# Even mixer's input projections: seven half-size products in place of eight, with the guest sums kept beside them

## The chip, the cores and the metric

The kernel is one program in fp32 on one core of a Trainium2 chip. The metric is device time in microseconds (us) of the whole program. TensorE (PE in the profile) multiplies, VectorE (DVE), ScalarE (ACT) and GpSimd (POOL) do the rest, and SyncE (SP) and ScalarE issue the DMAs. PSUM, where products land, is used here as six banks of 128 x 512 fp32 and a pair of banks kept aside.

## What is computed

Two transformer-like blocks of two layers each, on 256 latent and 256 context tokens of width 1024. The change lies in the first layer of the second block, the "even mixer", whose input projection is one product of 512 tokens with a 1024 x 3072 weight, cut into six parts of 512 columns:

```python
def even_mixer(h_lat, h_ctx, w_in, conv_w, q_g, k_g, rpb, w_out, need_ctx):
    def query_side(p):
        gb, gc, u, q = jnp.split(p, [CONV_CH, 2 * CONV_CH, 3 * CONV_CH], -1)
        y_conv = gb * dwconv3(gc * u, conv_w)
        return y_conv, rms_norm_2(split_heads(q, NA_HEADS), q_g)
    def kv_side(p):
        k, v = jnp.split(p, 2, -1)
        return rms_norm_2(split_heads(k, NA_HEADS), k_g), split_heads(v, NA_HEADS)
    p_lat = h_lat @ w_in
    ...
    p_ctx = h_ctx @ (w_in if need_ctx else w_in[:, EV_Q:])
```

The names in the kernel are q, k, b (gb), c (gc), u and v. Attention follows, then the output product.

Beside this, the kernel computes the modulation vectors of later layers ("ada" columns), as 128 x 1024 multiply-and-accumulate operations on VectorE. A stage carries a part of them as its "guest".

## The kernel before

The program is a list of stages. In each, every engine runs its own list of instructions in order, and semaphores tie the lists together. A stage with `joined = True` has no barrier ahead of it; `Attention` is not joined, so at its start TensorE, ScalarE and VectorE each drain and wait for the other two.

**Stage order around the change.** `Down` (the second dense product of the layer before, with its norm at the end), `EvenProject`, `Attention`, `Residual`, `HiddenSwiglu`. `Norm` writes the modulated activations `uT` (8 tiles of 128 features x 512 tokens), one tile at a time: VectorE scales a tile (L912) and modulates its context half (L743), ScalarE its latent half (L738). Before these products TensorE runs `keep_clock` (L777), eight matmul records that write to a bank nobody reads.

**`EvenProject` before.** Its order is q (4 tiles of 128 features), then k with the sums of squares of q's heads between its tiles ("sum" 0 to 3), then b with "sum" 4 to 7 (k's heads), then c with seven "flip" products for the attention's bias, then u, then v. [...] q's four tiles are run side by side, feature tile by feature tile, as `uT` arrives (`first_features`, L989); k, b, c and u go through L973, v through L997. A head sum needs a square (`head_square`, L2350, ScalarE), one small product (`head_sum`, L2356), a root (`rstd_act`, L756 and L757, ScalarE) and a scaling (`head_scale`, L2362, VectorE). q and k leave their banks by VectorE (L2448), b and c by ScalarE (L2434), u by VectorE straight into the short convolution (L2468 to L2476), v by both.

**The guest.** 24 items, each one DMA of 512 KB by ScalarE's queue (L672) into one of three rooms, and two sums on VectorE (L707), side 0 and side 1, each 128 x 1024. Side 0 multiplies by a row in the spare bank pair, which ScalarE copies there once (L688); side 1 by a row in SBUF. The load of item n+3 waits on ScalarE until both sums of item n are done, since it overwrites its room. Everything behind it on ScalarE waits too.

```python
for i, (kind, j) in enumerate(self.order):
    self.guest.loads(act, i - 1)
    if kind == "sum":
        rstd_act(act, B, ch, j, i, TOK, 64, RMS_EPS)
```

**Weights.** SP streams blocks of 1024 x 512 (2 MB) through four slots; a block is loaded once the block four places before it is used up.

**Seven for eight.** Class `Seven`, used by the other dense stages, computes a product of two 2x2-blocked matrices with seven half-size products ("11", "12", "S1", "22", "S2", "S4", "S3") in place of eight. GpSimd makes sums of weight blocks in the slot (L1172, L1173: eight operations a block of weights), VectorE four sums of token blocks once a stage (L1137), and each product has its own step of adding into the output (L1200 to L1214 on VectorE, L1189 on ScalarE for "11"). A product is 16 matmul records of 256 columns (L1159).

## Time and profile before

| what | value |
|---|---|
| median of 3 runs | 2692.83 us (2692.0 to 2696.75) |
| the profiled execution's own time | 2689.7 us |
| its span (first to last instruction) | 2687.7 us |
| mean granted TensorE clock | 0.989 of full speed |
| PE busy | 2578.5 us, 96% of the span |
| DVE, ACT, POOL busy | 54%, 21%, 23% |
| DMA | 446.71 MB, mean 166 GB/s |

The profile is read from the chain of work that ended last to the stretch of the change, then engine by engine within that stretch. Times in the timeline are from the span's start. The stage of the change lies between 1398 and 1576 us.

### The profile page before, as it was taken

Reading aid. Unit: us, or ns where it says so; the run is one execution under the profiler, and the core shown is the slowest. Engines: PE = TensorE matmul, PEld = TensorE weight load, DVE = VectorE, ACT = ScalarE, POOL = GpSimd, SP = SyncE. Lnnn points to the kernel's source line nnn. Section 1 sums busy time; section 2 is a strip of 40 time slices with the busy share of each in tenths; the row PEclk is TensorE's granted clock in tenths of the full one; section 3 lists DMA queues with packets and bytes.
Section 4 is the critical chain, followed back from the end, with each engine's and each line's share of the span. In section 5 each row is a group of like instructions: output and inputs, shape, how many; then the busy total and the mean of one; then the engine's idle time right before and its main releaser. Section 6 shows DMA issues by size and latency. Waiting matters only on the chain.

```text
span 2687.7 us, 38578 instructions
## 1 busy us (share of the span) xinstructions
PE 2578.5 (96%) x15598; PEld 1863.5 (69%) x15598; DVE 1449.7 (54%) x2762; ACT 570.3 (21%) x1141; POOL 619.0 (23%) x460
## 2 busy tenths in 40 slices
PE   8999999999989999999999999999999998999998
PEld 4779478888855665789974444788888746555554
DVE  2886388467757777532666652675555427310111
ACT  1216031100043433322022031100000316201110
POOL 0540044454400000047840000344454000000000
PEclk9999999999999999999999999999999999999999
DMA  9431146565242433444446310454543300599995
GB/s 330 157 135 69 50 172 204 185 214 186 83 111 75 114 84 94 151 159 164 151 134 208 136 63 32 165 179 174 177 139 131 109 28 1 207 416 411 416 400 236
DMA packets 222417, 446.71 MB, mean 166 GB/s; under 512 B 18873, under 2 KB 124152, under 8 KB 219162
## 3 DMA queue, kind: packets, MB, share of 16 engines
q1 hardware_dynamic: 180896, 329.78, 34.3%
q10 hardware_dynamic: 41338, 114.40, 12.7%
q8 instruction: 126, 2.06, 0.3%
q14 instruction: 57, 0.47, 0.1%
HBM read 443.01 MB, written 1.13 MB: 165 GB/s over the span
## 4 chain that ended last, share of the span: by engine, by line
PE 87%; DVE 7%; ACT 2%; DMA 1%; issue 1%; SPq 1%; POOL 0%; ACTq 0%; DVEq 0%; POOLq 0%
PE bank L1159 40%; PE bank L973 21%; PE bank L3069 5%; PE bank L3088 3%; PE bank L989 2%; PE bank L997 2%; PE bank_pair L3069 2%; PE bank L566 1%; DMA slot<-in_moe_w 1%; PE bank L2143 1%; PE bank L3105 1%; PE bank_pair L3088 1%; PE bank L2136 1%; PE bank L3042 1%; PE bank L2356 1%
## 5 line engine op out<-in xcount | busy, mean ns | idle before, releaser
L1159 PE MATMUL bank<-arena,slot 128*128 128x256 f32 (+1 forms) x3704 | 677.0, 344 | 6.3 <-DVE arena L1137 2.9
L1159 PEld LDWEIGHTS bank<-arena,slot 128*128 128x128 f32 x3704 | 606.2, 191 | 69.3 <-issue 8.0
L1172 POOL TENSOR_TENSOR slot<-slot 128x512 f32<-128x512 f32 (+3 forms) x228 | 299.7, 1314 | 1468.4 <-PE bank L1159 744.6
L973 PE MATMUL bank<-uT,slot 128*128 128x512 f32 (+2 forms) x1120 | 401.4, 514 | 3.0 <-ACT arena L2176 3.0
L1159 PE MATMUL bank<-uT,slot 128*128 128x256 f32 (+1 forms) x1920 | 379.1, 355 | 8.6 <-ACT uT L738 8.3
L1159 PEld LDWEIGHTS bank<-uT,slot 128*128 128x128 f32 x1920 | 328.2, 192 | 53.9 <-ACT uT L738 12.0
L1173 POOL TENSOR_TENSOR slot<-slot 128x512 f32<-128x512 f32 (+3 forms) x228 | 330.8, 1451 | 0.0
L973 PEld LDWEIGHTS bank<-uT,slot 128*128 128x128 f32 (+1 forms) x1120 | 211.2, 190 | 170.1 <-issue 158.1
L973 PE MATMUL bank<-arena,slot 128*128 128x256 f32 (+1 forms) x576 | 182.6, 480 | 3.4 <-DVE arena L1865 2.3
L973 PEld LDWEIGHTS bank<-arena,slot 128*128 128x128 f32 x576 | 110.6, 192 | 73.9 <-issue 65.9
L707 DVE SCALAR_TENSOR_TENSOR arena<-arena 128x1024 f32<-128x1024 f32 x88 | 125.5, 1431 | 1.6 <-DVEq L1640 0.2
L707 DVE SCALAR_TENSOR_TENSOR arena<-arena,bank_pair 128x1024 f32<-128x1024 f32 x83 | 100.7, 1214 | 2.4 <-issue 2.3
L2258 DVE SCALAR_TENSOR_TENSOR arena<-arena,vectors 128x512 f32<-128x512 f32 (+1 forms) x128 | 87.7, 685 | 4.5
L3203 DVE TENSOR_TENSOR arena<-bank_pair,arena 128x352 f32<-128x352 f32 x5 | 2.6, 516 | 142.4 <-PE bank_pair L3069 142.4
L3069 PE MATMUL bank<-slot,arena 128*32 128x352 f32 x984 | 77.5, 459 | 0.0
L1047 DVE SCALAR_TENSOR_TENSOR hT<-bank,mod,hT 128x256 f32<-128x256 f32 (+1 forms) x48 | 19.0, 435 | 101.6 <-PE bank L973 101.6
L1309 ACT ACTIVATE arena<-arena 128x2048 f32<-128x2048 f32 (+1 forms) x16 | 23.7, 1484 | 230.5 <-DVE arena L1214 114.7
L3203 DVE TENSOR_TENSOR arena<-bank,arena 128x352 f32<-128x352 f32 x16 | 7.9, 491 | 120.0 <-PE bank L3069 120.0
L989 PE MATMUL bank<-uT,slot 128*128 128x512 f32 (+1 forms) x192 | 65.9, 504 | 1.3 <-DVE uT L743 1.3
L997 PE MATMUL bank<-slot,uT 128*128 128x512 f32 (+1 forms) x192 | 63.5, 487 | 0.0
L3069 PE MATMUL bank<-arena 128*32 128x352 f32 x800 | 63.5, 459 | 0.0
L3069 PEld LDWEIGHTS bank<-slot,arena 128*32 128x32 f32 x984 | 32.9, 110 | 39.6 <-issue 34.6
(463 smaller groups left out, 3170.9 us busy)
## 6 DMA issues: line engine op xcount, KB each, us to landing
slot<-in_ffn_w SPq DMA_DIRECT2D x42, 2048.0 KB, 9.2
arena<-in_ada_wt ACTq DMA_DIRECT2D x99, 512.0 KB, 3.6
slot<-in_moe_w SPq DMA_DIRECT2D x62, 704.0 KB, 16.7
arena<-in_moe_w SPq DMA_DIRECT2D x52, 704.0 KB, 17.8
rstd<-in_ada_wt ACTq DMA_DIRECT2D x49, 512.0 KB, 3.6
slot<-in_moe_w SPq DMA_DIRECT2D x11, 2048.0 KB, 19.4
slot<-in_ssd_w_in SPq DMA_DIRECT2D x32, 512.0 KB, 7.0
uT<-in_ada_wt ACTq DMA_DIRECT2D x28, 512.0 KB, 3.6
```

Of the source, the lines that this page charges most:

```text
L566: ins = pe.matmul(bank[:, :], first_w[:, k, n * P:n * P + P], uT[:, k, :], start=(k == 0), stop=(k == KD - 1))
L707: ins = dve.scalar_tensor_tensor(out=self.room[n % ROOMS] if last else self.spare, in0=self.room[n % ROOMS], scalar=1.0, in1=self.row(blk, ...
L973: ins = pe.matmul(bank[0:m, 0:t1 - t0], w[:, k, c0:c0 + m], x[:, k, t0:t1], start=(k == 0), stop=(k == kt - 1))
L989: ins = pe.matmul(bank[0:m, 0:t], w[:, k, c0:c0 + m], uT[:, k, 0:t], start=(k == 0), stop=(k == KD - 1))
L997: ins = pe.matmul(bank[:, 0:c1 - c0], x[:, k, t * P:t * P + P], w[:, k, c0:c1], start=(k == 0), stop=(k == kt - 1))
L1159: ins = pe.matmul(bank[:, u * n:u * n + n], left[:, k, u * P:u * P + P], right[:, k, :], start=(k == 0), stop=(k == self.h - 1))
L1172: pool.tensor_tensor(out[:, :, 0:c], x[:, :, 0:c], y[:, :, 0:c], op)
L1173: pool.tensor_tensor(out[:, :, c:2 * c], x[:, :, c:2 * c], y[:, :, c:2 * c], op)\
L2136: pe.matmul(o, s_xdt[k % 2][:, h, :], s_m[k % 2][:, h, :], start=True, stop=False)
L2258: ins = dve.scalar_tensor_tensor(out=acc, in0=s_raw[:, j, 0:n, tap:tap + LAT], scalar=vc("conv_w", 32 * tap + f), in1=acc, op0=ALU.mult, o ...
L3069: ins = pe.matmul(bank[32 * g:32 * g + 32, 0:FG], x, w[:, 0, c:c + FG], start=(k == 0), stop=(k == KD - 1))
L3088: ins = pe.matmul(banks[s][32 * c:32 * c + 32, 0:DG], m_turned_hid[:, q, s, :], w[:, q - a, c * DG:c * DG + DG], start=(q == 0), stop=(q = ...
```

## The change

`EvenProject` takes its six blocks through `Seven`. Each block is seven products of 16 matmul records of 256 columns; q's and k's "11" and "12" come first. The head sums 0 to 3 stand behind k's "S1", "22", "S2" and "S4", the sums 4 to 7 behind the same products of b, the flips one behind each product of c. The short convolution is taken off u's eviction and runs on VectorE between v's evictions, and the closing step of the guest (`guest.dve`) moves from ahead of u to the stage's end. The stage becomes `pooled` (GpSimd forms weight sums). One of the four slots is reserved for the stage: three quarters of it hold token sums and the last quarter is the guest's third room, which was in the arena before. The guest's 24 items are spread over 33 products.

```diff
-        even_guest = (rooms(arena_at(11264, D), arena_at(12288, D))[0:2] + rooms(arena_at(0, D))[0:1],
-                      condition_rows(arena_at(21760, 2 * D), both_sides))
+        even_guest = (rooms(arena_at(11264, D), arena_at(12288, D))[0:2], condition_rows(arena_at(21760, 2 * D), both_sides))
...
+            UNITS = {"q": 1536, "k": 2048, "b": 0, "c": 512, "u": 1024, "v": 2560}
...
             def pe(self, pe, B):
...
+                store = W.reserve(full_sem, B.base)
+                self.seven = Seven(uT[:, :, :], 0, store=store)
+                self.guest.room.append(store[:, 3 * D:4 * D].rearrange("p (a c) -> p a c", a=2))
...
-                        feature_major(pe, B, i, w, j * P, uT, KD, 0, TOK)
...
+                        self.seven.product(pe, B.empty(pe, i), views[kind], j, kind == "q", streamed, rows=kind == "v")
...
+            def pool(self, pool, B, ch):
+                for u, n in zip(self.UNITS, self.blocks):
+                    Seven.pool(pool, B, W.arrived(pool, n), self.at(u))
...
             def act(self, act, B, ch):
...
-                for n in range(2):
-                    head_square(act, self.head(n)[0], n, TOK)
                 for i, (kind, j) in enumerate(self.order):
                     self.guest.loads(act, i - 1)
                     if kind == "sum":
+                        if j % 4 == 0:
+                            for n in (j, j + 1):
+                                head_square(act, self.head(n)[0], n, TOK)
                         rstd_act(act, B, ch, j, i, TOK, 64, RMS_EPS)
...
             def dve(self, dve, B, ch):
                 dve_link(ch, dve.memset(arena[:, 15872:15872 + 8 * (LAT + 2)], 0.0))
+                dve.wait_ge(S("u_lat").sem, self.u_ready[0])
+                dve.wait_ge(S("u_ctx").sem, self.u_ready[1])
+                for step in (1, 2, 4, 3):
+                    self.seven.token_sum(dve, step)
...
+                        if kind == "v" and j != "S3":
+                            for f in {"12": (0,), "S1": (1,), "22": (2,), "S2": (3,)}.get(j, ()):
+                                self.convolve(dve, ch, f)
+                self.guest.dve(dve, ch)
...
-        even_places = [3, 3] + [4] + [p + d for p in (6, 8, 10, 12, 14, 16, 18, 20, 23, 26) for d in (0, 1)] + [28]
+        even = [i for i, (kind, _) in enumerate(EvenProject.listed()) if kind not in ("sum", "flip")]
+        even_places = [even[2 + 30 * n // 23] for n in range(24)]
```

Line numbers of the changed kernel are one lower in the shared helpers (L2350 becomes L2349, L707 becomes L706, L672 becomes L671) and higher from `EvenProject` on. Three places show what is moved.

ScalarE at the stage's start, before: the squares of heads 0 and 1 (L2350) stand behind the first three guest loads (L672), which wait for nothing in this stage.

```order
L2422 DMA arena<-in_ev_rpb 64x6x64 x16
L677 DMA arena<-conditions 128x1024 x2
L672 DMA arena<-in_ada_wt 128x1024 [waits guest_summed] x3
L2350 ACTIVATE halves<-arena 128x512 [waits head] x2
L688 ACTIVATE bank_pair<-arena 128x1024 [waits guest_summed,guest_rows_landed]
L672 DMA arena<-in_ada_wt 128x1024 [waits guest_summed] x2
```

The same place in the changed kernel, up to the squares of heads 0 and 1 (L2349); L1188 are the evictions of q's and k's "11".

```order
L2447 DMA arena<-in_ev_rpb 64x6x64 x16
L676 DMA arena<-conditions 128x1024 x2
L671 DMA arena<-in_ada_wt 128x1024 [waits guest_summed] x2
L671 DMA slot<-in_ada_wt 128x1024 [waits guest_summed]
L1188 ACTIVATE arena<-bank 128x2x256 [waits products]
L687 ACTIVATE bank_pair<-arena 128x1024 [waits guest_summed,guest_rows_landed]
L1188 ACTIVATE arena<-bank 128x2x256 [waits products]
L671 DMA arena<-in_ada_wt 128x1024 [waits guest_summed] x2
L671 DMA slot<-in_ada_wt 128x1024 [waits guest_summed]
L671 DMA arena<-in_ada_wt 128x1024 [waits guest_summed] x2
L671 DMA slot<-in_ada_wt 128x1024 [waits guest_summed]
L2349 ACTIVATE halves<-arena 128x512 [waits head] x2
```

The two squares now stand behind six more guest loads, the last of which (of item 8) waits for item 5's second sum.

VectorE in the changed kernel, the last of the work that this load waits for: evictions of q's "S4" (L1210) and "S3" (L1213) and k's "S1" (L1201), guest sums (L706) of items 4 and 5, then the first head scaling (L2361).

```order
L1210 TENSOR_TENSOR arena<-arena,bank 128x2x256 [waits bank_free3,products]
L706 SCALAR_TENSOR_TENSOR arena,mod<-arena,bank_pair 128x1024 [waits steps_dve,guest_landed1,guest_rows_copied]
L1213 TENSOR_TENSOR arena<-arena,bank 128x1024 [waits bank_free4,products]
L706 SCALAR_TENSOR_TENSOR arena,mod<-arena 128x1024 [waits bank_free5,steps_dve]
L706 SCALAR_TENSOR_TENSOR arena,mod<-slot,bank_pair 128x1024 [waits steps_dve,guest_landed2,guest_rows_copied]
L1201 TENSOR_TENSOR arena<-arena,bank 128x2x256 [waits products]
L706 SCALAR_TENSOR_TENSOR slot,mod<-slot,arena 128x1024 [waits steps_dve]
L706 SCALAR_TENSOR_TENSOR arena,mod<-arena,bank_pair 128x1024 [waits steps_dve,guest_landed0,guest_rows_copied]
L2361 SCALAR_TENSOR_TENSOR arena<-arena,vectors,rstd 128x512 [waits root]
```

Before, VectorE had summed no guest item when it had done q's last tile; now the sums of items 0 to 5 stand among the evictions of q's and k's products.

VectorE at the stage's end, changed kernel: the last convolution (L2468 to L2475), v's last two evictions, the guest's closing step (L720 to L419), and the first operation of attention (L2650).

```order
L2468 TENSOR_TENSOR arena<-arena 128x2x256
L2470 TENSOR_SCALAR arena<-arena,vectors 128x512 [waits steps_dve]
L2472 SCALAR_TENSOR_TENSOR arena<-arena,vectors 128x512 [waits steps_dve] x2
L2475 TENSOR_TENSOR arena<-arena 128x512 [waits steps_dve]
L1210 TENSOR_TENSOR arena<-arena,bank 128x2x256 [waits bank_free3,products,steps_dve]
L1213 TENSOR_TENSOR arena<-arena,bank 128x2x2x256 [waits bank_free4,products]
L720 TENSOR_TENSOR mod<-mod,vectors 128x16 [waits guest_summed]
L720 TENSOR_TENSOR mod<-mod,vectors 128x16 [waits steps_dve] x2
L416 TENSOR_SCALAR mod<-mod 128x16 [waits steps_dve]
L419 TENSOR_TENSOR mod<-mod,vectors 128x16 [waits steps_dve]
L2650 TENSOR_REDUCE small<-bank 128x1 [waits steps_dve,wide_products,stage_done_act,stage_done_pe]
```

Before, only two copies of v's tiles (L2479) stood between the last convolution and attention.

## Rows read from the trace of the kernel before

**Rows 1.** Page, part 4: chain of work that ended last, by engine.

```profile
PE 87%; DVE 7%; ACT 2%; DMA 1%; issue 1%; SPq 1%; POOL 0%; ACTq 0%; DVEq 0%; POOLq 0%
```

**Rows 2.** Timeline of PE, the even stage: start, length, line, operands, count, [idle before].

```profile
1398.37 27.63 PE L989 MATMUL bank<-uT,slot 128*128 128x512 f32 x64
...
1520.26 27.63 PE L973 MATMUL bank<-uT,slot 128*128 128x512 f32 x64
1547.72 27.63 PE L997 MATMUL bank<-slot,uT 128*128 128x512 f32 x64
1576.08 2.42 PE L2527 MATMUL bank<-arena 64*128 64x512 f32 x12 [0.72 <-ACTq L3311]
```

**Rows 3.** Timeline of PE in the first `HiddenRelu2`, products of 256 columns.

```profile
417.86 10.52 PE L1159 MATMUL bank<-uT,slot 128*128 128x256 f32 x48
428.22 7.07 PE L1159 MATMUL bank<-arena,slot 128*128 128x256 f32 x32
```

**Rows 4.** Timeline of PE at the start of `HiddenSwiglu`, behind the same norm.

```profile
1685.88 1.39 PE L1159 MATMUL bank<-uT,slot 128*128 128x256 f32 x4
...
1694.95 14.47 PE L1159 MATMUL bank<-uT,slot 128*128 128x256 f32 x58 [2.44 <-ACT uT L738]
1709.26 2.97 PE L1159 MATMUL bank<-arena,slot 128*128 128x256 f32 x13
```

**Rows 5.** Timeline of all engines, the same start.

```profile
1692.52 1.75 DVE L912 TENSOR_TENSOR uT<-hT,rstd 128x512 f32<-128x512 f32 x1
...
1694.31 0.99 ACTq L677 DMA_DIRECT2D arena<-conditions  x2
```

**Rows 6.** Stretches: from:to, us, PE busy, granted clock, DMA share, GB/s.

```profile
1696.00:1698.00 2.00, 2.00 (x7) 0.50 1.01 287
```

**Rows 7.** Timeline of ACT and its DMA queue, the even stage.

```profile
1404.70 10.83 ACTq L2422 DMA_DIRECT2D arena<-in_ev_rpb  x16
1415.56 1.11 ACTq L677 DMA_DIRECT2D arena<-conditions  x2
1416.71 3.60 ACTq L672 DMA_DIRECT2D arena<-in_ada_wt  x3
1424.26 0.63 ACT L2350 ACTIVATE halves<-arena 128x512 f32<-128x512 f32 x1 [18.96 <-DVE arena L2448]
...
1425.62 1.01 ACT L688 ACTIVATE bank_pair<-arena 128x1024 f32<-128x1024 f32 x1
...
1450.89 0.69 ACT L756 ACTIVATE rstd<-bank,eps 128x512 f32<-128x512 f32 x1 [7.53 <-DVE arena L707]
```

**Rows 8.** DMA issues, 1404 to 1440 us: count, size, us to landing.

```profile
arena<-conditions ACTq DMA_DIRECT2D x2, 512.0 KB, 7.6
```

**Rows 9.** Groups of DVE by shape, 1400 to 1576 us: busy us, mean ns.

```profile
L707 DVE SCALAR_TENSOR_TENSOR arena<-arena 128x1024 f32<-128x1024 f32 x24 | 29.2, 1220 | 0.6
```

**Rows 10.** Timeline of DVE, one convolution and the guest's close, the even stage.

```profile
1520.93 0.58 DVE L721 TENSOR_TENSOR mod<-mod,vectors 128x16 f32<-128x16 f32 x3
...
1521.76 0.17 DVE L419 TENSOR_TENSOR mod<-mod,vectors 128x16 f32<-128x16 f32 x1
1527.33 0.69 DVE L2468 TENSOR_TENSOR arena<-bank,arena 128x512 f32<-128x512 f32 x1 [5.39 <-PE bank L973]
...
1530.15 0.69 DVE L2476 TENSOR_TENSOR arena<-arena 128x512 f32<-128x512 f32 x1
```

**Rows 11.** Groups of DVE by shape, 355 to 650 us, dense stages with GpSimd at work.

```profile
L707 DVE SCALAR_TENSOR_TENSOR arena<-arena,bank_pair 128x1024 f32<-128x1024 f32 x27 | 32.6, 1214 | 0.0
L707 DVE SCALAR_TENSOR_TENSOR arena<-arena 128x1024 f32<-128x1024 f32 x16 | 25.6, 1602 | 0.1
L1208 DVE TENSOR_TENSOR arena<-arena,bank 128x1024 f32<-128x1024 f32 x8 | 9.7, 1218 | 9.2 <-PE bank L1159 9.2
```

**Rows 12.** Timeline of POOL and DVE at the end of `Down`.

```profile
1376.91 1.37 DVE L840 TENSOR_TENSOR arena<-arena 128x256 f32<-128x256 f32 x1
1377.96 1.46 POOL L1173 TENSOR_TENSOR slot<-slot 128x512 f32<-128x512 f32 x1
...
1381.59 0.42 DVE L840 TENSOR_TENSOR arena<-arena 128x256 f32<-128x256 f32 x1
```

More of the change, by code:

```diff
@@ L2445, in dve @@
                     self.guest.sums(dve, ch, i - 1)
-                    if kind in "qk":
-                        x, _ = self.head(j if kind == "q" else 4 + j)
-                        dve.tensor_copy(x, B.full(dve, i)[:, :]).then_inc(*S("head").given())
-                        B.release(dve, i)
                     if kind == "sum":
```

110 lines of the change are left out of this document (62 added, 48 removed).

## The prediction, made before any run of the changed kernel

> **What bounds the kernel now.** I read the chain of work that ended last first: 87% of it is TensorE [rows 1], so time is won where TensorE has fewer matmuls, as long as nothing else ends last there. Then the timeline of TensorE over the even stage [rows 2]. The reader is to see that it has no idle before its first matmul of attention at 1576.08: blocks of 64 records follow each other at 1547.72 - 1520.26 = 27.46 us, and q's block has the same length as u's and v's (27.63), although it is fed while `uT` is still being written. The stage runs from 1398.37 to 1547.72 + 27.46 = 1575.18, that is 176.8 us, of which 6 x 27.46 = 164.8 are the projections and 12.0 the head sums and flips. So the stage is all TensorE. Third, what the other engines do in that stretch, since the change gives them more work and TensorE less time to hide it: ScalarE's queue [rows 7] and VectorE's groups [rows 9, 10]. Last, how the same scheme runs in the stages that have it already [rows 3 to 6, 11].
>
> **Removed: matmul time.** 48 records of 256 columns take 428.22 - 417.86 = 10.36 us [rows 3], 0.2159 us each, so a product of 16 takes 3.454 us and a block of seven 24.18. Six blocks save 6 x (27.46 - 24.18) = **-19.7 us**. That is only there if TensorE never waits.
>
> **Added: the start.** Before, all eight `uT` tiles feed four feature tiles at once, 3.4 us of work per `uT` tile, and TensorE never starves. Now the first two products take one `uT` tile at a time and only 0.43 us of work with it. The nearest rows are the start of `HiddenSwiglu`, behind the same kind of norm and the same `keep_clock`: from 1685.88 to the end of the fifth product at 1709.26 it is 23.4 us [rows 4] where 5 x 3.454 = 17.3 are work, so **6.1 us** are lost. They are the wait for the tiles, GpSimd's first weight sums holding up a scaling of `uT` on VectorE (1.75 us) [rows 5], and 58 records in 14.3 us where 12.5 would do, at a granted clock of 0.50, the lower level of 1.2 GHz [rows 6], after 2.44 us of idle. I take it whole; it turns out not to matter, because of the next step.
>
> **Added: the wait at the first head sum.** This is the term that decides. TensorE's eleventh product is head sum 0, which needs the square of head 0 on ScalarE. ScalarE's list, in front of that square, has the load of guest item 8, which waits for VectorE's second sum of item 5. ScalarE is in order: in the trace of before its root at 1450.89 stood idle 7.53 us behind a guest load, released by VectorE's L707 [rows 7], without cost there, since TensorE had the squares already. So I follow that chain.
> - ScalarE issues 16 bias loads, 2 conditions rows and 3 guest loads before anything else. In `HiddenSwiglu` this began 1694.31 - 1685.88 = 8.4 us after the first product [rows 4, 5]; here it began 6.3 us after it, at 1404.70 [rows 7]. So all shifts by 2.1 us: the conditions rows are issued from 1417.7 and the second lands 7.6 us after its issue [rows 8], at 1425.8.
> - Their copy into the bank pair, 1.01 us [rows 7], ends at 1426.8. VectorE can start its first guest sum at 1427.1.
> - From there to item 5's second sum VectorE has 12 sums at 1.22 us [rows 9] and seven evictions: five of 512 columns at 0.69 (as L2468's) [rows 10] and two of 1024 at 1.22 [rows 11]. 14.6 + 5.9 = 20.5 us, so 1447.6.
> - Side-1 sums read both inputs from SBUF. Where GpSimd is at work such sums take 1.60 us, those with the bank pair 1.21 [rows 11]. GpSimd works on q's and k's weights in about the first 8 us of this, over three of the six side-1 sums: 3 x 0.38 = 1.1 us, so 1448.7.
> - One load issue of about 0.33, the square of 0.63 [rows 7] and three hand-overs: 1.4 us. TensorE starts head sum 0 at **1450.1**.
>
> Without any wait it would start at 1398.37 + 10 x 3.454 = 1432.9. **+17.2 us**, and this contains the 6.1 of the start: a faster start would only mean a longer wait. The bounds: 14.6 (no slow sums, rows 1.5 us sooner) and 20.5 (all six side-1 sums slow, guest data 2 us late).
>
> GpSimd and those sums are also where a page speaks: the Trainium skill, "GPSIMD Engine Reference", section "Specifications", says that GpSimd's SBUF interfaces are shared with VectorE and that instructions of VectorE with two SBUF inputs contend. The trace agrees (1602 against 1214 ns). Taken as true of every such instruction, all six side-1 sums would be slow, and the sum over them 2.3 us in place of my 1.1.
>
> **Added: the clock behind that wait.** After 11 us of idle I expect the lower clock again. Its price is that of the row, 14.3 - 12.5 = **+1.8 us** (at least 0.9).
>
> **Added: the second wait.** Head sum 4 behind b's "S1" meets the same: the squares of heads 4 and 5 stand behind the load of item 13, which needs item 10's second sum, and VectorE does that after it has evicted b's "S1". Nothing is in arrears there: 0.69 + 1.22 + 1.4 + 0.1 = **+3.4 us** (2.5 to 4.5). The other head sums have their squares long before.
>
> **Moved: the end.** Before, attention's first matmul came 0.9 us after the last product (1576.08 against 1575.18). Now four convolutions of 1530.15 + 0.69 - 1527.33 = 3.5 us [rows 10] stand between v's evictions. Counted from the start of v's "11": "12" ends at 6.9, its eviction at 7.8; then convolution, "S1", convolution, "22", convolution, "S2", convolution, "S4", "S3" is 4 x 3.5 + 3 x 0.69 + 2 x 1.22 = 18.5 us without a pause, to 26.3. The guest's close, 1.0 us [rows 10], and the barrier, 0.4, make it 27.7, against TensorE's 24.2: a gap of 3.5 to 4.2. GpSimd's weight sums for v fall on two of these convolutions, whose operations have two SBUF inputs; a 0.42 us operation took 1.37 beside GpSimd [rows 12], so about 1 us is lost per GpSimd operation met, of which there are two to four. I take a gap of 6.8, **+5.9 us** (3.3 to 7). Attention then starts on a cold TensorE: **+0.8 us** (0 to 1.8), half the clock's price, as its first stretch waits for other engines anyway.
>
> **Moved: into the norm of `Down`.** GpSimd takes up q's first weight sum as soon as it has ended `Down`'s at 1379.4 [rows 12], beside three short SBUF operations of VectorE on which the norm waits (L840 at 1381.59 among them). **+0.7 us** (0 to 1.3).
>
> **At nothing.** Three slots in place of four: c, u and v wait for q, k and b to be used up, which is two blocks (over 45 us) before each is needed. GpSimd's eight operations a block, some 11 us at 1.4 [rows 12], lie beside 24 us of products. VectorE's sum for a block of b is 5.2 of evictions, 13.7 of guest sums and 3.0 of scalings, 22 us beside 24.2 + 3.4 of TensorE: full, but under. The flips and head sums cost what they did.
>
> **Sum.** -19.7 + 17.2 + 1.8 + 3.4 + 5.9 + 0.8 + 0.7 = **+10.1 us**. Against the profiled execution: span 2687.7 to 2697.8, its time 2689.7 to 2699.8. The median of the runs is 3.1 above that execution, so I add the same 10.1 to it: **2702.9 us**. With all bounds low it is +1.6, with all high +17.2: 2694.4 to 2710.0.
>
> **Rivals.** *The guest is ahead* (faster): the case where item 5 is summed before TensorE has done k's "S1". It decides at 1398.37 + 6.1 + 34.5 = 1439.0; VectorE would have to begin its guest sums 10 us before 1427, or be 10 us quicker. In `HiddenSwiglu`, with a guest as dense, TensorE had no idle behind 1694.95 in the rows that follow; but no square there waits behind a load. Then the start costs 6.1, the sum 1.7, the rest stands at its low end: -19.7 + 6.1 + 1.7 + 3.3 = -8.6, 2684 us. *It cancels* (no change): the same waits, with landing early, GpSimd out of the way and the clock up, about +2, 2695 us. For it: the margins of the norm and of attention may swallow their terms. *VectorE is short throughout* (slower still): with 80% of TensorE's time filled, side-1 sums at over 2 us (their mean in the dense stages is 1.60) would let evictions fall six banks behind, and TensorE wait in b, c and u too. 11 sums a block at 0.8 more is 9 a block, less the 5.6 of room: some 3 a block more, +17 to +20, 2711 us. That seven products are not made is no case: the order has 16 records of 256 columns each, 42 times.
>
> **How the numbers follow.** Forecast 0.67 (2698 to 2708); cancels 0.16; faster 0.07; short throughout 0.10. A measurement of this kernel tells about 0.2% from no change, 5.4 us: faster is below 2687.4, slower above 2698.2. So 0.07, 0.16, 0.77. The range reaches into the second and last case: 2694 to 2711.
>
> **What would show it.** Right: TensorE idle of about 11 us ahead of the first L2355, released by ScalarE's L2349, with ScalarE's idle before it released by VectorE's L706; a second idle of some 3 us at the fifth L2355; clock 0.50 behind the first; some 7 us between v's last product and attention. Wrong: head sum 0 within 3 us of k's "S1"; or idle spread over b, c and u, released by evictions.

## Result, and the profile after

| kernel | median | ratio to before, 95% interval | span of the profiled execution | clock |
|---|---|---|---|---|
| before | 2693.9 us (2692.0 to 2696.75) | | 2687.7 us | 0.989 |
| changed | 2705.15 us (2702.06 to 2706.82) | 1.0043 [1.0033, 1.0053] | 2702.8 us | 0.982 |

The medians are of six runs each. The changed kernel is slower by 0.43%, 11.3 us between the medians (forecast +10.1; 2702.9, range 2694 to 2711). TensorE's share of the chain fell by two points against [rows 1] though it has less to do:

```profile
PE 85%; DVE 8%; ACT 2%; DMA 2%; issue 1%; ACTq 1%; POOL 0%; SPq 0%; DVEq 0%; POOLq 0%
```

Timeline of TensorE in the even stage of the changed kernel (start, length, line, operands, count, [idle before <- releaser]), against [rows 2]:

```profile
1399.71 1.38 PE L1158 MATMUL bank<-uT,slot 128*128 128x256 f32 x4
...
1408.78 14.38 PE L1158 MATMUL bank<-uT,slot 128*128 128x256 f32 x58 [2.43 <-ACT uT L737]
...
1451.52 2.07 PE L2355 MATMUL bank<-halves,const 128*128 128x512 f32 x2 [11.11 <-ACT halves L2349]
...
1484.76 1.13 PE L2355 MATMUL bank<-halves,const 128*128 128x512 f32 x2 [2.97 <-ACT halves L2349]
...
1552.16 3.62 PE L1158 MATMUL bank<-slot 128*128 128x256 f32 x16
...
1576.34 3.62 PE L1158 MATMUL bank<-slot 128*128 128x256 f32 x16
...
1586.49 3.91 PE L2557 MATMUL bank<-arena 64*128 64x512 f32 x12 [6.54 <-DVEq L3342]
```

Four things to see. The "S3" of u and of v stand 1576.34 - 1552.16 = 24.18 us apart, so the block costs what was forecast and 19.7 us of work are gone. Then the three idles: 11.11 us ahead of the first head sum, 2.97 ahead of the fifth, 6.54 ahead of attention. From the stage's start to attention's first matmul it is 186.78 us, where before it was 177.71.

Why TensorE waits 11 us is read on ScalarE, then on VectorE. ScalarE, against [rows 7]:

```profile
1408.13 10.82 ACTq L2447 DMA_DIRECT2D arena<-in_ev_rpb  x16
1418.98 1.82 ACTq L676 DMA_DIRECT2D arena<-conditions  x2
...
1428.03 1.03 ACT L687 ACTIVATE bank_pair<-arena 128x1024 f32<-128x1024 f32 x1 [3.85 <-DMA arena<-conditions]
...
1450.46 0.33 ACTq L671 DMA_DIRECT2D slot<-in_ada_wt  x1
1450.84 1.15 ACT L2349 ACTIVATE halves<-arena 128x512 f32<-128x512 f32 x2 [21.26 <-DVE slot L706]
```

VectorE in the same stretch, against [rows 9]; each row is one operation (the short reads of the accumulator between them are left out):

```profile
1429.49 1.22 DVE L706 SCALAR_TENSOR_TENSOR arena<-arena,bank_pair 128x1024 f32<-128x1024 f32 x1 [4.51 <-DMA arena<-in_ada_wt]
...
1431.24 1.49 DVE L706 SCALAR_TENSOR_TENSOR arena<-arena 128x1024 f32<-128x1024 f32 x1
...
1434.40 1.77 DVE L706 SCALAR_TENSOR_TENSOR arena<-arena 128x1024 f32<-128x1024 f32 x1
...
1449.20 1.22 DVE L706 SCALAR_TENSOR_TENSOR slot<-slot,arena 128x1024 f32<-128x1024 f32 x1
```

Bottom up: the square of head 0 (L2349, 1450.84) could have had its input at 1445.92, when VectorE ended its eviction of q's "S3"; its engine had just issued a guest load, which waited for VectorE's sum in that slot (1449.20 to 1450.35). VectorE had been at work since 1429.49 with no pause over 0.4 us and could not begin sooner, because the rows and loads were issued behind 10.82 us of bias loads.

The granted clock behind the first idle and behind the second (two-microsecond stretches; PEclk is the third number from the end), against [rows 6]:

```profile
1452.00:1454.00 2.00, 2.00 (x4) 0.88 (x4) 0.00 (x0) 0.36 (x1) 0.00 (x0) 0.50 0.56 225
...
1486.00:1488.00 2.00, 2.00 (x11) 1.77 (x10) 0.58 (x1) 1.76 (x3) 0.00 (x0) 1.00 0.31 125
```

The lower level of 1.2 GHz after 11.11 us of idle, the full 2.4 GHz after 2.97.

### The profile page after: what moved, and what is told of

It is laid out like the page before. It is cut to its first block, busy times and chain, and to the rows that moved or that the text cites. A ratio compares the mean times of both kernels' runs of the same rounds, so it can differ in the third digit from the quotient of the medians.

```text
span 2702.8 us, 39284 instructions
## 1 busy us (share of the span) xinstructions
PE 2574.4 (95%) x15886; PEld 1922.4 (71%) x15886; DVE 1490.3 (55%) x2792; ACT 568.1 (21%) x1137; POOL 687.6 (25%) x508
## 4 chain that ended last, share of the span: by engine, by line
PE 85%; DVE 8%; ACT 2%; DMA 2%; issue 1%; ACTq 1%; POOL 0%; SPq 0%; DVEq 0%; POOLq 0%
PE bank L1158 43%; PE bank L972 17%; PE bank L3099 5%; PE bank L3118 3%; PE bank_pair L3099 2%; PE bank L988 1%; PE bank L996 1%; PE bank L566 1%; PE bank L2142 1%; DMA arena<-in_moe_w 1%; PE bank L3135 1%; PE bank_pair L3118 1%; PE bank L2135 1%; PE bank L3072 1%; PE bank L2355 1%
## 5 line engine op out<-in xcount | busy, mean ns | idle before, releaser
L1171 POOL TENSOR_TENSOR slot<-slot 128x512 f32<-128x512 f32 (+3 forms) x252 | 334.3, 1326 | 1412.4 <-PE bank L1158 868.8
L1158 PE MATMUL bank<-uT,slot 128*128 128x256 f32 (+1 forms) x2240 | 452.9, 359 | 11.8 <-ACT uT L737 11.5
L1158 PEld LDWEIGHTS bank<-uT,slot 128*128 128x128 f32 x2240 | 388.9, 192 | 71.0 <-ACT uT L737 17.1
L1172 POOL TENSOR_TENSOR slot<-slot 128x512 f32<-128x512 f32 (+3 forms) x252 | 366.2, 1453 | 0.0
L972 PE MATMUL bank<-uT,slot 128*128 128x256 f32 (+2 forms) x864 | 289.4, 490 | 2.9 <-ACT arena L2175 2.9
L972 PEld LDWEIGHTS bank<-uT,slot 128*128 128x128 f32 (+1 forms) x864 | 161.9, 190 | 110.3 <-issue 98.6
L1158 PE MATMUL bank<-slot 128*128 128x256 f32 x528 | 120.3, 383 | 0.0
L706 DVE SCALAR_TENSOR_TENSOR arena<-arena 128x1024 f32<-128x1024 f32 x80 | 118.9, 1491 | 1.4 <-DVE arena L1213 0.4
L1158 PEld LDWEIGHTS bank<-slot 128*128 128x128 f32 x528 | 101.1, 192 | 20.0 <-issue 6.2
L706 DVE SCALAR_TENSOR_TENSOR arena<-arena,bank_pair 128x1024 f32<-128x1024 f32 x75 | 90.8, 1213 | 5.3 <-DMA arena<-in_ada_wt 4.5
L1199 DVE TENSOR_TENSOR arena<-arena,bank 128x512 f32<-128x512 f32 (+1 forms) x39 | 24.0, 617 | 81.0 <-PE bank L1158 65.0
L1188 ACT ACTIVATE arena<-bank 128x512 f32<-128x512 f32 (+1 forms) x39 | 20.7, 533 | 221.8 <-PE bank L1158 217.1
```

The lines of the kernel that those rows point to most:

```text
L706: ins = dve.scalar_tensor_tensor(out=self.room[n % ROOMS] if last else self.spare, in0=self.room[n % ROOMS], scalar=1.0, in1=self.row(blk, ...
L972: ins = pe.matmul(bank[0:m, 0:t1 - t0], w[:, k, c0:c0 + m], x[:, k, t0:t1], start=(k == 0), stop=(k == kt - 1))
L1158: ins = pe.matmul(bank[:, u * n:u * n + n], left[:, k, u * P:u * P + P], right[:, k, :], start=(k == 0), stop=(k == self.h - 1))
L1171: pool.tensor_tensor(out[:, :, 0:c], x[:, :, 0:c], y[:, :, 0:c], op)
L1172: pool.tensor_tensor(out[:, :, c:2 * c], x[:, :, c:2 * c], y[:, :, c:2 * c], op)\
```

## The experiments

Ten kernels, each with one or a few moves undone or added. From their timelines I took three distances, all from the first matmul of the stage: to the first L2355, to the fifth, and to attention's first matmul. In brackets stands the idle ahead of it. They are of the one profiled execution; the medians are of all runs, and each ratio is to the kernel before as run beside that kernel (medians 2693.2 to 2693.9).

| kernel | first L2355 | fifth L2355 | attention | median, us | ratio to before |
|---|---|---|---|---|---|
| before | | | 177.71 | 2693.9 | |
| changed | 51.81 (11.11) | 85.05 (2.97) | 186.78 (6.54) | 2705.15 | 1.0043 [1.0033, 1.0053] |
| e1_bias_late | 44.34 (3.55) | 80.97 (7.06) | 184.91 (6.53) | 2701.35 | 1.0027 [1.0016, 1.0038] |
| e2_squares_first | 47.93 (8.80) | 77.99 (0) | 179.61 (6.54) | 2695.65 | 1.0010 [1.0000, 1.0019] |
| e3_conv_early | 51.81 (11.12) | 85.04 (2.97) | 183.43 (3.20) | 2701.14 | 1.0021 [1.0012, 1.0030] |
| e4_all_three | 40.64 (0) | 73.42 (5.01) | 174.35 (3.19) | 2691.44 | 0.9992 [0.9983, 1.0000] |
| e5_gpsimd_waits | 50.21 (12.96) | 82.83 (2.96) | 184.55 (6.53) | 2700.58 | 1.0026 [1.0017, 1.0036] |
| e6_guest_later | 39.39 (0) | 70.38 (3.22) | 173.85 (6.89) | 2691.73 | 0.9995 [0.9985, 1.0004] |
| e8_short_sums | 42.49 (1.91) | 73.96 (1.91) | 175.68 (6.53) | 2690.3 | 0.9986 [0.9977, 0.9996] |
| e9_spread | 40.61 (0) | 68.22 (0) | 166.49 (3.19) | 2685.41 | 0.9959 [0.9945, 0.9973] |
| e10_spread_waits | 36.86 (0) | 64.47 (0) | 162.73 (3.18) | 2676.55 | 0.9936 [0.9922, 0.9950] |
| e11_conv_pair | 36.88 (0) | 64.48 (0) | 163.06 (3.49) | 2679.03 | 0.9945 [0.9931, 0.9958] |

**The bias loads moved.** ScalarE's 16 bias loads leave the head of its list.

```diff
-for b in range(2):                       # ahead of self.guest.begin(act)
-    for raw, first, heads in m_braw:
-        ... act.dma_start(raw[64 * b:64 * b + 64, h, :, :], src)
+RPB_AT = {("k", "S3"), ("b", "11"), ("b", "12"), ("b", "S2")}
+if (kind, j) in RPB_AT:
+    for b, raw, first, h in rpb[0:4]:
+        ... act.dma_start(raw[64 * b:64 * b + 64, h, :, :], src)
```

> The changed kernel with one thing moved: ScalarE's 16 loads of the attention bias, which it issues ahead of the guest's rows and first loads, go out four at a time behind k's "S3" and b's "11", "12" and "S2". Nothing is left out. My theory (head sum 0 waits on the chain ScalarE's issues, rows, copy, guest sums, load, square): the rows are asked for some 10 us sooner, the first guest sum falls from 1429.5 to about 1419.5, item 5 is summed by about 1440, which is when TensorE comes to head sum 0 of itself (1440.4), so its idle of 11.1 us falls to under 2, and the lower clock behind it goes: 11 to 13 us less than the changed kernel, about 2693. The wait at head sum 4 (3.0) and the gap ahead of attention (6.5) stay. Rival, VectorE is short of room whatever the start: the sums only come sooner and the evictions fall behind, the idle moves into b and c: 0 to 4 us less. Rival, the first wait was idle that the start would have cost anyway: under 3 us less.

The time fell by 3.8 us, a third of what I expected. The first guest sum came at 1418.06, 11.4 us sooner, as expected, and the first idle fell, but to 3.55, and a new one came at the fifth head sum. TensorE, then ScalarE of this kernel:

```profile
1443.97 1.93 PE L2355 MATMUL bank<-halves,const 128*128 128x512 f32 x2 [3.55 <-ACT halves L2349]
...
1480.60 2.08 PE L2355 MATMUL bank<-halves,const 128*128 128x512 f32 x2 [7.06 <-ACT halves L2349]
```

```profile
1442.91 0.33 ACTq L671 DMA_DIRECT2D slot<-in_ada_wt  x1
1443.29 1.15 ACT L2349 ACTIVATE halves<-arena 128x512 f32<-128x512 f32 x2 [26.41 <-DVE slot L706]
...
1463.63 11.56 ACTq L2451 DMA_DIRECT2D arena<-in_ev_rpb  x8
```

Two lessons. VectorE is no longer in arrears (it stands idle 1.63 us ahead of the eviction of q's "S3" and sums as its places come), and yet the square waits: the sum that releases the load has its place behind VectorE's eviction of k's "S1", so eviction, sum, issue and square follow the product one after the other, whatever the start. That is the 3.4 us that the prediction worked out for head sum 4, now at head sum 0 as well. And the loads that I moved take 1.45 us each there (11.56 / 8), where at the head of the list they took 0.68 (10.82 / 16): eight of them in a row came to stand ahead of the squares of heads 4 and 5. So of the 11.1 us, 7.6 came from the late start, the rest from the order of ScalarE's list, and the edit put a wait of its own in the place of what it won. By its number (3.8) and by the idle that moved into b, this run looks like the rival "VectorE is short of room". It is not: just ahead of that idle VectorE itself stood still, waiting for ScalarE's eviction of b's "11", which came behind the eight bias loads.

```profile
1475.93 0.69 DVE L1199 TENSOR_TENSOR arena<-arena,bank 128x512 f32<-128x512 f32 x1 [8.50 <-ACT arena L1188]
```

**The squares ahead of the load.**

```diff
 for i, (kind, j) in enumerate(self.order):
+    if (kind, j) in (("k", "S1"), ("b", "S1")):
+        for n in ((0, 1) if kind == "k" else (4, 5)):
+            head_square(act, self.head(n)[0], n, TOK)
     self.guest.loads(act, i - 1)
     if kind == "sum":
-        if j % 4 == 0:
-            for n in (j, j + 1):
-                head_square(act, self.head(n)[0], n, TOK)
         rstd_act(act, B, ch, j, i, TOK, 64, RMS_EPS)
```

> The changed kernel with ScalarE's squares of heads 0 and 1 (4 and 5) moved ahead of the one guest load that stood in front of them, to k's "S1" (b's "S1"). Nothing is left out. My theory: at b the square no longer waits for VectorE's second sum of item 10, so the idle of 3.0 us at the fifth L2355 goes; at k one item's two sums, one eviction and one issue leave the chain, 2.4 + 0.7 + 0.3 + hand-over, so the first L2355 starts 4 to 5 us sooner, at about 1447, and its idle falls from 11.1 to about 6.7. The clock still falls behind it. 7 us less in all (5.5 to 8), about 2698. Rival, the square waits for its eviction by VectorE and not for the load: the idle in front of both stays within 1 us, and the time with it.

The first L2355 came 51.81 - 47.93 = 3.9 us sooner and the second idle is gone, 7.2 us in the stage. The medians are 9.5 apart, more than the 5.5 to 8 expected; 1.6 of it is the start, below. At the fifth L2355 the wait was the load, and not the eviction, as the rival had it: the idle is gone with the evictions unchanged. TensorE of this kernel, then ScalarE at heads 4 and 5:

```profile
1405.45 12.79 PE L1158 MATMUL bank<-uT,slot 128*128 128x256 f32 x58 [2.44 <-ACT uT L737]
...
1444.31 2.08 PE L2355 MATMUL bank<-halves,const 128*128 128x512 f32 x2 [8.80 <-ACT halves L2349]
```

```profile
1468.84 1.15 ACT L2349 ACTIVATE halves<-arena 128x512 f32<-128x512 f32 x2 [0.58 <-DVE arena L706]
```

At the first L2355 the rival is half right. The squares of q's heads need VectorE's eviction of q's "S3", which stands behind guest sums. In the changed kernel it ended 4.9 us ahead of the square; here, with the load out of the way, it is what the square waits for. VectorE's eviction and the squares of heads 0 and 1 in this kernel:

```profile
1442.33 1.22 DVE L1213 TENSOR_TENSOR arena<-arena,bank 128x1024 f32<-128x1024 f32 x1
```

```profile
1443.63 1.15 ACT L2349 ACTIVATE halves<-arena 128x512 f32<-128x512 f32 x2 [16.95 <-DVEq L2503]
```

The idle in brackets of the first L2355 is 8.80 and not the 6.7 I wrote, and that is a finding of its own: in this execution the clock stayed up through the start (12.79 us for 58 records, 14.38 in the changed kernel, after the same idle), so TensorE was only sooner at the same wait. A gain ahead of a wait is paid out as idle. It also prices the clock: from first to fifth L2355 is 30.06 us here and 27.61 in e9_spread, which has no idle ahead of either, so the fall behind this wait costs 2.45 us.

**The convolutions and the close sooner.**

```diff
-for f in {"12": (0,), "S1": (1,), "22": (2,), "S2": (3,)}.get(j, ()):
+for f in {"11": (0,), "12": (1,), "S1": (2,), "22": (3,)}.get(j, ()):
     self.convolve(dve, ch, f)
+if (kind, j) == ("v", "S4"):
+    self.guest.dve(dve, ch)
-self.guest.dve(dve, ch)                  # behind v's "S3"
```

> The changed kernel with VectorE's four convolutions one eviction sooner each (v's "11", "12", "S1", "22" in place of "12", "S1", "22", "S2") and the guest's close moved from behind v's "S3" to behind its "S4". Nothing is left out. My theory (VectorE's queue ends last, in arrears by its own convolutions): it starts them 3.5 us sooner and has 1 us less to do behind the last product, so TensorE's idle ahead of attention (6.5 released by DVEq) falls to about 2, and the time by 4.5 us (3 to 5.5) to about 2701. Rival, the gap is contention with GpSimd's weight sums, which end late: VectorE gains the 1.0 us of the close and little else, 0 to 1.5 us less. Rival, what attention waits for is elsewhere (bias, ScalarE): no change.

The gap fell from 6.54 to 3.20, 3.3 us, which is the mechanism at three quarters of its size, and 4 us between the medians. VectorE of this kernel shows both sides, a pause behind the first convolution and contention in the third:

```profile
1564.31 0.69 DVE L1199 TENSOR_TENSOR arena<-arena,bank 128x512 f32<-128x512 f32 x1 [1.25 <-PE bank L1158]
...
1572.79 2.42 DVE L2472 SCALAR_TENSOR_TENSOR arena<-arena,vectors 128x512 f32<-128x512 f32 x2
```

**All three.** (The three diffs above together.)

> The changed kernel with the three moves together: bias loads later, squares of heads 0, 1, 4 and 5 ahead of the guest load, convolutions and the guest's close earlier. Nothing is left out. My theory has three separate waits, each with its own cause, so the gains add: 11.1 + 1.8 of clock at head sum 0, 3.0 at head sum 4, 4.5 ahead of attention: 20 us less than the changed kernel (16 to 22), about 2685, which is 9 us or 0.3% below the kernel before. Left over of the block saving of 19.7 are then 6 for the start, 2 ahead of attention, 1.3 in the norm and 2 in attention. Rival, VectorE is short throughout: the total gain stays under 8 us and idle appears in b, c and u.

First idle and its clock gone as expected, the gap as in e3_conv_early, but 5.01 us ahead of the fifth L2355: again the bias loads of b, 11.3 us for twelve (8.27 + 3.02), with both squares done only behind them. The stage is 12.4 us shorter and the time 13.7, not 20. "Short throughout" is out: no idle in c, u or v in any of these kernels.

**The bias loads in pairs, where ScalarE waits anyway.**

```diff
-RPB_AT = {("k", "S3"), ("b", "11"), ("b", "12"), ("b", "S2")}
-if (kind, j) in RPB_AT:
-    for b, raw, first, h in rpb[0:4]:
+if 2 <= i < 10:
+    for b, raw, first, h in rpb[0:2]:
```

> As the kernel with all three moves, but the 16 bias loads go out two at a time behind the guest's loads of the third to tenth step of the stage, where ScalarE only waits. Nothing is left out. In the two kernels that moved them behind b's first products, ScalarE spent 1.45 us on each and came late to the squares of heads 4 and 5: idle of 7.1 and 5.0 us at the fifth L2355. My theory: that second wait was made by where I put the loads and goes altogether, with the clock behind it; the first stays away, since the guest's sums need each load only when VectorE has come to it, three rooms later. 5 + 1 us less than the kernel with all three moves, about 2685.5, 8 us or 0.3% below the kernel before. Rival, the loads' cost on ScalarE follows them: the chain of guest loads slips by 11 us in all, the sums too, and the wait at the first L2355 comes back with 3 us or more: 2690 or above.

2685.41 us, as forecast, and no idle at any head sum. ScalarE, one of the pairs, and TensorE at the first head sum:

```profile
1424.11 1.28 ACTq L2453 DMA_DIRECT2D arena<-in_ev_rpb  x2
```

```profile
1442.39 1.02 PE L2355 MATMUL bank<-halves,const 128*128 128x512 f32 x2
```

So the same 19.7 us of saved work make this kernel 0.41% faster than the one before, with nothing changed but the order of ScalarE's list and of VectorE's end.

**GpSimd waits for `uT`.**

```diff
 for u, n in zip(self.UNITS, self.blocks):
+    if u == "q":
+        pool.wait_ge(S("u_lat").sem, self.u_ready[0])
+        pool.wait_ge(S("u_ctx").sem, self.u_ready[1])
     Seven.pool(pool, B, W.arrived(pool, n), self.at(u))
```

> The changed kernel with one wait added: GpSimd takes up q's weight sums only when all of uT is written. Nothing is left out. It tests two terms. (a) The norm of Down: GpSimd's operations beside VectorE's at 1380.8 (1.58 us where 0.48 stood before) are gone, so the stage begins 1.3 us sooner. (b) The start is contained in the wait at head sum 0: the scaling of uT that takes 1.75 us beside GpSimd is quick and TensorE loses some 2 us less at the start, but ScalarE's issues begin with the last uT tile, 1.3 to 2 us sooner within the stage, and the first L2355 moves with these alone. GpSimd's four sums of q come later beside the guest's side-1 sums, which costs 0.4 to 1 back. In all 2 to 3 us less than the changed kernel, 2702 to 2703. Rival, the start is paid on its own: 4 us or more less. Rival, GpSimd's late start makes q's or k's seven-product weights late: an idle of TensorE released by POOL in the first block, and no gain.

TensorE's start and first L2355 here, and VectorE's last operation but a few of `Down`:

```profile
1405.19 12.79 PE L1158 MATMUL bank<-uT,slot 128*128 128x256 f32 x58 [0.35 <-ACT uT L737]
...
1448.42 2.08 PE L2355 MATMUL bank<-halves,const 128*128 128x512 f32 x2 [12.96 <-ACT halves L2349]
```

```profile
1380.40 0.48 DVE L1446 SCALAR_TENSOR_TENSOR hT<-halves,mod,hT 128x256 f32<-128x256 f32 x1
```

Both terms show. L1446 is back at 0.48. TensorE is ready for the first L2355 at 50.21 - 12.96 = 37.25 us in place of 51.81 - 11.11 = 40.70, 3.45 sooner, but starts only 1.6 sooner, with the sooner issues of ScalarE, and the idle has grown from 11.11 to 12.96. That is what "contained" means, and within the stage the rival that the start is paid on its own is out. The number does not say so by itself: to attention it is 186.78 - 184.55 = 2.2 us, with the norm 3.3, but the medians are 4.6 apart, above the 2 to 3 expected and within the rival's "4 us or more". The 1.3 us beyond the 3.3 lie outside of these distances and stay open.

**The same wait where nothing contains it.** (The diffs of e9_spread and e5_gpsimd_waits together.)

> The kernel with all moves and the bias loads two at a time, and GpSimd waiting for all of uT before its first weight sum. Nothing is left out. With the waits at head sums gone the start is no longer contained in anything, so here the same wait of GpSimd should be worth its whole price: 1.3 us in the norm and about 2 of the 6 of the start: 3 to 4 us below the kernel without it, about 2682, 0.4% below the kernel before. Rival: the weight sums come too late for q's third product and TensorE waits for POOL instead, no gain or a loss of 2 to 4.

Now the first L2355 is 40.61 - 36.86 = 3.75 us sooner, and all of it reaches attention (166.49 against 162.73). With 1.1 for the norm that is 4.9 us, more than the 3 to 4 of the forecast; the medians are 8.9 apart, though the intervals of the two ratios still overlap at their ends (0.9945 to 0.9950). Of the 9.7 us between the two spans 4.6 stand ahead of `Down`'s end, in code that is the same, so I take 4.9 as shown and leave the rest open. Against the kernel before it is 0.64% faster, the best of all.

**The convolutions in a pair.**

```diff
-for f in {"11": (0,), "12": (1,), "S1": (2,), "22": (3,)}.get(j, ()):
+for f in {"11": (0, 1), "12": (2,), "S1": (3,)}.get(j, ()):
```

> The kernel with all moves and GpSimd waiting, and VectorE's four convolutions in v's block once more drawn together: two behind the eviction of "11", one behind "12", one behind "S1". Nothing is left out. In the kernels with one each behind "11", "12", "S1" and "22" VectorE still stands idle 1.25 us behind the first, waiting for "12", and the gap ahead of attention is 3.2 us. My theory (the gap is VectorE's arrears): that pause is used, the gap falls to 2.0, the rest being the last two evictions and the barrier; the lower clock in attention's first stretch stays. 1.2 us less, about 2675. Rival, shorter idle also keeps the clock up in attention: 3 us less. Rival, the gap is the last eviction, the barrier and the bank's hand-over alone: nothing.

Nothing won: the gap is 3.49 against 3.18, the times are not told apart. VectorE and TensorE:

```profile
1546.55 3.47 DVE L2476 SCALAR_TENSOR_TENSOR arena<-arena,vectors 128x512 f32<-128x512 f32 x2
```

```profile
1560.30 2.42 PE L2562 MATMUL bank<-arena 64*128 64x512 f32 x12 [3.49 <-DVEq L3347]
```

The pause of 1.25 us is gone, but the convolutions now lie beside more of GpSimd's weight sums: these two operations take 3.47 us, 1.54 where GpSimd is still. Moving work of VectorE nearer to GpSimd's gave the gain back. The rival "the last eviction and the barrier alone" gives the same number. One more row speaks against it: the last product ends at 1560.30 - 3.49 = 1556.81, and VectorE comes to its eviction only 2.1 us later.

```profile
1558.88 1.22 DVE L1213 TENSOR_TENSOR arena<-arena,bank 128x1024 f32<-128x1024 f32 x1 [0.21 <-DVE mod L419]
```

So the gap is that lateness (arrears, contention and the guest's close ahead of it) and 1.4 us of eviction and barrier, and my 1.2 us left the contention out. The clock did stay up in attention's first twelve matmuls (2.42 us), as the second rival had it, without the time showing it.

**The guest's sums shortened.** They are over 8 of 1024 columns, so this kernel leaves that part of the computation out.

```diff
-ins = dve.scalar_tensor_tensor(out=self.room[n % ROOMS] if last else self.spare, in0=self.room[n % ROOMS], scalar=1.0,
-                               in1=self.row(blk, s), ...
+ins = dve.scalar_tensor_tensor(out=(self.room[n % ROOMS] if last else self.spare)[:, :, 0:4],
+                               in0=self.room[n % ROOMS][:, :, 0:4], scalar=1.0, in1=self.row(blk, s)[:, :, 0:4], ...
```

> The changed kernel with the guest's 48 sums of this stage over 8 of 1024 columns each: it leaves out that part of the computation, but keeps every load, wait and place. It prices the guest on VectorE alone. My theory: the arrears are VectorE's sums (1.22 us each), so sum 5 follows TensorE's k "S1" at once and only the in-phase part stays: eviction, the short sum, one issue, the squares, about 2 to 2.5 us at the first L2355 in place of 11.1 and the same in place of 3.0 at the fifth. The clock behind the first does not fall. The convolutions are untouched, so the gap of 6.5 ahead of attention stays. 8.8 + 1.8 + 0.7: 11 us less than the changed kernel (9 to 12). Rival, the wait is the landing of the guest's loads and rows, 7.6 us and more, and not the sums: the idle stays above 7 and the time falls by under 4.

The waits of TensorE over the whole stage (us in total, times, longest) in this kernel:

```profile
PE bank L2561 <- DVEq L3346: 6.5, 1, 6.5
...
PE bank L2358 <- ACT halves L2352: 3.8, 2, 1.9
```

1.91 us at both places, the in-phase part without its sum, and 11.1 us less from start to attention, as expected. Two things were not: the medians are 14.9 us apart and not 9 to 12, of which the stage shows 11.1 and the rest stays open, and the clock did fall behind the first 1.91 us (0.50 from 1444 to 1446), though not behind the second. With rows and loads as late as in the changed kernel, the landing alone costs no more than this: the arrears are the sums of 1.22 us that pile up while VectorE waits for the rows, and either an earlier start or shorter sums removes them.

**The guest begun later.**

```diff
-even_places = [even[2 + 30 * n // 23] for n in range(24)]
+even_places = [even[9 + 24 * n // 23] for n in range(24)]
```

> The changed kernel with the 24 guest items begun seven products later: they stand over 24 products (k's "S1" to the end of u) in place of 30. Nothing is left out. Another way around the chain: at head sum 0 no guest load stands in front of the square, so the idle of 11.1 us there falls to under 1.5 and the clock stays up: 10 to 12 us less at this place. The other end: VectorE has 48 sums in 3.4 blocks, 14 of 1.22 a block, with 5.2 of evictions and in b 3.0 of scalings, 25.4 us beside some 25 of TensorE in b: full to the edge, so the wait at head sum 4 grows from 3.0 to 4 to 6 and some idle released by evictions may show in b and c. Net 8 us less than the changed kernel (5 to 11), about 2697. Rival, VectorE is short: evictions in arrears by more than the six banks hold, idle spread over b, c and u, and the gain given back.

More than expected: 12.9 us in the stage, 13.4 between the medians. No guest load stands ahead of the first square, and that idle is gone whole. The profiled execution is the fastest of the ten (2685.6), and 1.6 of the 12.9 are its clock, which stayed up at the start (12.79 us for the 58 records); that is not the edit's. At the fifth L2355 the idle is 3.22 in place of 2.97, now with the clock falling behind it, and the gap ahead of attention grew from 6.54 to 6.89: from the fifth L2355 to attention it is 103.47 us in place of 101.73, so 1.7 were taken back, not the 3 that I had put down for a VectorE that is full in b. No idle in b, c or u was released by an eviction, so 14 guest sums a block fit beside seven products.

## Why the prediction held, step by step

**Removed, -19.7.** Held: 24.18 us between the "S3" of two blocks, 3.45 us between products.

**The start, 6.1, contained.** TensorE comes to the first head sum at 40.70 where the products alone need 34.54: 6.16. That it is contained was shown by e5_gpsimd_waits (a start 3.45 sooner, 1.85 of it paid out as idle) and by e2_squares_first.

**The first wait, +17.2.** 6.16 + 11.11 = 17.27. The chain is the one forecast, and two of its steps were off against each other: the first guest sum began 29.78 us into the stage and not 28.73. Of that 0.9 is the rows' copy, which ended at 29.35 and not 28.43 (ScalarE took 1.82 us to issue the two rows in place of 1.11), and for the rest the profile names the sum's own load (DMA in the row at 1429.49); and VectorE's work from there to the end of item 5 took 1450.35 - 1429.49 = 20.86 where I had 21.6. Of six side-1 sums three were slow, 1.49, 1.77 and 1.77, which is 1.4 us against my 1.1. The Trainium skill, "GPSIMD Engine Reference", section "Specifications", has VectorE instructions with two SBUF inputs contend with GpSimd. The trace agrees: the three side-1 sums beside GpSimd's operations were slow, the three without it were not, and the side-0 sums at 1432.66 and 1436.11, beside it too but with one input from the bank pair, kept 1.21. So the 2.3 us, which took all six as slow, were too many here for want of overlap, not of contention.

**Clock behind it, +1.8.** Under-sized: 2.45 us by e2_squares_first against e9_spread, 2.7 in the changed kernel (85.05 - 51.81 - 2.97 - 27.61). I had priced it by a stretch in which part of the work waits for `uT` anyway.

**Second wait, +3.4.** 2.97 measured, no fall of the clock behind it.

**End, +5.9.** The last product ends at about 1576.34 + 3.45 = 1579.79, attention starts at 1586.49, a gap of 6.7 (6.8 forecast). VectorE's queue is what ends last:

```profile
1571.26 2.43 DVE L2472 SCALAR_TENSOR_TENSOR arena<-arena,vectors 128x512 f32<-128x512 f32 x2
...
1584.06 1.22 DVE L1213 TENSOR_TENSOR arena<-arena,bank 128x1024 f32<-128x1024 f32 x1
1585.20 0.58 DVE L720 TENSOR_TENSOR mod<-mod,vectors 128x16 f32<-128x16 f32 x3
```

The first two convolutions took 4.9 and 5.5 us where the last two, with GpSimd still, took 3.5 each: 3.4 us of contention, of which I had allowed 2 to 4. Sum from the stage's start to attention: -19.7 + 17.3 + 2.7 + 3.0 + 5.8 = +9.1, the 9.07 measured.

**Norm of `Down`, +0.7.** 1.10: one operation met GpSimd, 1.58 us in place of 0.48 (in e5_gpsimd_waits and before). VectorE, then GpSimd, of the changed kernel, against [rows 12]:

```profile
1380.79 1.58 DVE L1446 SCALAR_TENSOR_TENSOR hT<-halves,mod,hT 128x256 f32<-128x256 f32 x1
```

```profile
1379.60 1.26 POOL L1171 TENSOR_TENSOR slot<-slot 128x512 f32<-128x512 f32 x1
1380.83 1.26 POOL L1172 TENSOR_TENSOR slot<-slot 128x512 f32<-128x512 f32 x1
```

**Attention's cold start, +0.8.** From attention's first matmul to ScalarE's first L823 (L824 before) of the next stage it is 56.77 us in the kernel before and 59.07 in the changed one, 2.3 us more:

```profile
1632.85 0.63 ACT L824 ACTIVATE arena<-hT 128x512 f32<-128x512 f32 x1 [9.51 <-DVE hT L1047]
```

```profile
1645.56 0.63 ACT L823 ACTIVATE arena<-hT 128x512 f32<-128x512 f32 x1 [9.51 <-DVE hT L1046]
```

The cold start itself is near its price. TensorE's next group of matmuls, before, changed, and in e6_guest_later:

```profile
1582.03 1.58 PE L2534 MATMUL bank_pair<-const,uT 128*128 128x128 f32 x8 [3.54 <-DVE uT L2643]
```

```profile
1593.37 1.97 PE L2564 MATMUL bank_pair<-const,uT 128*128 128x128 f32 x8 [2.97 <-DVE uT L2673]
```

```profile
1578.93 1.09 PE L2564 MATMUL bank_pair<-const,uT 128*128 128x128 f32 x8 [2.24 <-DVE uT L2673]
```

The first twelve matmuls take 3.91 us in place of 2.42, but the next group begins 6.88 us behind the first matmul in place of 5.95: 0.93 us get through. The other 1.4 come from that group on, where the clock is down a second time (0.50 from 1594 to 1598; before, it fell only here, for some 3 us). Whether it does is not tied to the gap: e6_guest_later has a longer gap (6.89), 4.64 us for the twelve and 6.87 to the next group, but no second fall, and takes 56.31, less than the kernel before; e11_conv_pair starts with the clock up (2.42) and takes 57.96. Over the changed kernel and its variants the distance lies between 56.31 and 59.13. So what the sum left out is the later fall, and that the change causes it is not shown.

**The rest.** Up to that row the changed kernel is 12.7 us behind, at the end 15.1 in span, while the medians are 11.3 apart. The last 2.4 us and more lie in stages that the change doesn't touch, and their cause is not shown beyond differences of this kind. Before and changed, the stretches around the same matmuls of a later attention (its first at 2212.76 and at 2227.17; the second stretch begins 3.6 us earlier in the program):

```profile
2202.00:2222.00 20.00, 15.04 (x49) 6.62 (x47) 8.69 (x31) 6.53 (x18) 0.00 (x0) 1.00 0.00 0
```

```profile
2220.00:2240.00 20.00, 15.66 (x68) 7.51 (x66) 11.80 (x43) 9.29 (x27) 0.00 (x0) 0.91 0.00 0
```

The idle of 3.42 us in both is the same, with a fall of the clock in one execution and none in the other; up to the same matmul (2242.96 and 2257.67) it costs 0.3 us. The stage's start, too, lies anywhere from 1396.1 to 1401.8 us in the eleven profiled executions with the change or a variant of it, though only GpSimd's wait (1.1 us) differs ahead of it. So I compare distances within the stage and, for the time, medians. The terms of this pair of executions add up to -19.7 + 17.3 + 2.7 + 3.0 + 5.8 + 1.1 + 2.3 = +12.5, 2.4 over the forecast, while the medians are 1.2 over it. The mechanism held, but that the time came so near is in part luck: three terms were too small (the clock, the norm, attention), and the execution of the kernel before that was profiled is 4.2 us faster than its median.

**The rivals.** "It cancels" and "short throughout" did not come. "The guest is ahead" was mis-stated, and this is the one flaw of reasoning in the text: it said that the wait goes once VectorE has summed item 5 before TensorE is through k's "S1". VectorE cannot, however early it starts, since that sum has its place behind the eviction of k's "S1"; e1_bias_late was ahead, and kept 3.55 us. What decides is what stands ahead of the square on ScalarE. The forecast of the time does not hang on it, but whoever had followed it would have mended the wrong thing, as I did first.

## What to carry to other kernels

When a change shortens an engine's work, list what the in-order engines that feed it have ahead of the one operation it waits for, DMA issues included: an issue that waits for a semaphore holds up everything behind it. A wait behind which a slower start is hidden also hides the gain of a faster one, so mend the last wait first and price the others again. Work that is moved keeps its price only if its new neighbours are looked at: bias loads and convolutions both took it back here.

## What the hardware showed that was not expected

- The same DMA issue costs ScalarE differently by place: 0.68 us a piece for 16 in a row at the stage's start, 1.45 for eight in a row in b's block (1.03 in e4_all_three), 0.64 in pairs. What makes it so the traces don't tell.
- The length of an idle alone doesn't tell whether the clock falls behind it. In e8_short_sums it fell behind 1.91 us at the first head sum and stayed up behind 1.91 at the fifth. After 2.97 us at the fifth L2355 it stayed up; after 2.43 and 2.44 at the start it fell in the changed kernel (58 records in 14.38 us) and not in e2_squares_first (12.79); ahead of attention it fell after 3.18 us in e10_spread_waits and not after 3.49 in e11_conv_pair:

```profile
1558.82 4.64 PE L2562 MATMUL bank<-arena 64*128 64x512 f32 x12 [3.18 <-DVEq L3347]
```

- Two operations of VectorE that take 1.54 us together took 2.43 and 3.47 beside GpSimd, and one of 0.48 took 1.58; GpSimd's own went from 1.27 to 2.08 and 2.25. It is not only operations with two tensors from SBUF: the convolution's scaling (L2470, one 128x512 tensor read) took 1.38 and 1.57 us in v's first two convolutions, beside GpSimd, and 0.49 in the last two.
